# Units of the gate z placed between the pairs of query units

### What is the reference?

```python
h = rms_norm(x, g_pre)
proj = h @ w_in
qa, ka, va, za, qb, kb, vb, zb, gl = jnp.split(proj, IN_SPLITS, axis=-1)
ya = chunked_relbias_attention(qa, ka, va, rel_bias) * jax.nn.silu(za)   # 8 heads, band of 9 chunks of 64
yb = sliding_window_gqa_sinks(qb, kb, vb, sinks) * jax.nn.silu(zb)       # 8 query heads, 2 kv heads
gates = jax.nn.sigmoid(gl).reshape(b, s, 2, d)
merged = gates[:, :, 0] * (ya @ w_branch_a) + gates[:, :, 1] * (yb @ w_branch_b)
out = x + rms_norm(merged @ w_out, g_post)
```

### What was edited?

On TensorE each query pair is now followed by one quarter of z's first half; the second half follows after the fourth pair, and the first scores move from between the two halves of z to between the second and third quarter of its second half. The weights are laid out in the order in which they are used, and ScalarE and VectorE split them and do the steps on queries and z in that order.

```diff
-U_VA, U_KB, U_VB, U_KA, U_Q, U_Z, U_G, U_M, U_O, UNITS = 0, 4, 5, 6, 10, 18, 26, 42, 50, 58
+U_VA, U_KB, U_VB, U_KA, U_G, U_M, U_O, UNITS = 0, 4, 5, 6, 26, 42, 50, 58
+U_Q = (10, 13, 16, 19)
+U_Z = ((12, 15, 18, 21), (22, 23, 24, 25))
...
             def z_half(br):
-                act.wait_ge(unit_done, U_Z + 4 * br + 4)
+                act.wait_ge(unit_done, U_Z[br][-1] + 1)
...
-            for hp in range(HP):
-                split_hi(U_Q + 2 * hp + 3)
-                split_hi(U_Q + 2 * hp + 4)
-                q_high(hp)
-            for u in range(U_Q + 11, U_Z + 7):
-                split_hi(u)
-            z_half(0)
-            split_hi(U_Z + 7)
-            exps(0)
-            split_hi(U_G)
-            split_hi(U_G + 1)
+            for u in range(U_Q[0], U_G - 1):
+                split_hi(u + 3)
+                for hp in range(HP):
+                    if u == U_Q[hp] + 1:
+                        q_high(hp)
+                if u == U_Z[0][-1]:
+                    z_half(0)
+                if u == U_Z[1][1]:
+                    exps(0)
...
-            for hp in range(HP):
-                split_lo(U_Q + 2 * hp + 3)
-                q_scale(hp)
-                split_lo(U_Q + 2 * hp + 4)
-                q_low(hp)
-            for u in range(U_Q + 11, U_Z + 7):
-                split_lo(u)
-
-            dve.wait_ge(bias_ready, BIAS_OPS)
-            dve.wait_ge(dist_ready, 2)
-            dve.wait_ge(nsink_ready, 1)
-            softmax_args(0)
-            z_gate(0)
-            for u in range(U_Z + 7, U_G + 2):
-                split_lo(u)
+            for u in range(U_Q[0], U_G - 1):
+                for hp in range(HP):
+                    if u == U_Q[hp] + 1:
+                        q_scale(hp)
+                split_lo(u + 3)
+                for hp in range(HP):
+                    if u == U_Q[hp] + 1:
+                        q_low(hp)
+                if u == U_Z[0][-1]:
+                    z_gate(0)
+                if u == U_Z[1][1]:
+                    dve.wait_ge(bias_ready, BIAS_OPS)
+                    dve.wait_ge(dist_ready, 2)
+                    dve.wait_ge(nsink_ready, 1)
+                    softmax_args(0)
...
-            for hp in range(HP):
-
-                pe.wait_ge(k_done, 2 + hp // 2)
-                for br in range(2):
-                    u = U_Q + 2 * hp + br
-                    pe.wait_ge(lo_ready, u + 1)
-                    for k in range(KT):
-                        mm = three(ps[:, BANK_Q[hp], br * OWN:br * OWN + OWN], w_tile(u, k), x_cols(k, HALO), k == 0, k == KT - 1)
-                    mm.then_inc(unit_done, 1)
-
-            for br in range(2):
-                if br:
-
-                    pe.wait_ge(q_done, HP)
-                    scores_of(0)
-                else:
-
-                    pe.wait_ge(k_done, HP + 1)
-                for u in range(U_Z + 4 * br, U_Z + 4 * br + 4):
-                    pe.wait_ge(lo_ready, u + 1)
-                    for part in range(2 * TO):
-                        row_part(u, BANK_Z[br], part)
+            def q_unit(hp, br):
+                u = U_Q[hp] + br
+                pe.wait_ge(lo_ready, u + 1)
+                for k in range(KT):
+                    mm = three(ps[:, BANK_Q[hp], br * OWN:br * OWN + OWN], w_tile(u, k), x_cols(k, HALO), k == 0, k == KT - 1)
+                mm.then_inc(unit_done, 1)
+
+            def z_unit(br, quarter):
+                u = U_Z[br][quarter]
+                pe.wait_ge(lo_ready, u + 1)
+                for part in range(2 * TO):
+                    row_part(u, quarter, BANK_Z[br], part)
+
+            pe.wait_ge(k_done, 2)
+            q_unit(0, 0)
+            q_unit(0, 1)
+            pe.wait_ge(k_done, HP + 1)
+            z_unit(0, 0)
+            q_unit(1, 0)
+            q_unit(1, 1)
+            z_unit(0, 1)
+            q_unit(2, 0)
+            q_unit(2, 1)
+            z_unit(0, 2)
+            q_unit(3, 0)
+            q_unit(3, 1)
+            z_unit(0, 3)
+            z_unit(1, 0)
+            z_unit(1, 1)
+            pe.wait_ge(q_done, HP)
+            scores_of(0)
+            z_unit(1, 2)
+            z_unit(1, 3)
```

More of the change, by code:

```diff
@@ L555, in q_scale @@
                 cols = ps[:, BANK_Q[hp], :].rearrange("p (b n) -> p b n", b=2)
-                dve.wait_ge(unit_done, U_Q + 2 * hp + 2)
+                dve.wait_ge(unit_done, U_Q[hp] + 2)
                 dve.scalar_tensor_tensor(out=cols, in0=cols, scalar=HD ** -0.5,
@@ L817, in mT_tile, with row_part @@
                 return mT_hi[:, k, t * P:t * P + P], mT_lo[:, k, t * P:t * P + P]
-            def row_part(u, bank, part):
+            def row_part(u, quarter, bank, part):
                 i, t = divmod(part, TO)
-                k = 2 * ((u - U_Z) % 4) + i
+                k = 2 * quarter + i
                 mm = three(ps[:, bank + t, :], x_tile(k, TH + t), w_row(u, i), k == 0, k == KT - 1)
@@ L833, in gate_part @@
                         pe.wait_ge(gate_read, TO * (g - 1) + part + 1)
-                    row_part(u, BANK_G, part)
+                    row_part(u, (u - U_G) % 4, BANK_G, part)
             def scores_of(s):
@@ L1088, in lay_out @@
     units += [columns(w[:, c_ka + n * P:c_ka + n * P + P]) for n in range(HP)]
+    middle = {}
     for n in range(HP):
-        units += [columns(w[:, c_qa + n * P:c_qa + n * P + P]), columns(qb[:, n * P:n * P + P])]
-    units += [rows(a, i) for a in (w[:, c_za:c_za + HALF], zb) for i in range(4)]
+        middle[U_Q[n]] = columns(w[:, c_qa + n * P:c_qa + n * P + P])
+        middle[U_Q[n] + 1] = columns(qb[:, n * P:n * P + P])
+    for br, a in enumerate((w[:, c_za:c_za + HALF], zb)):
+        middle.update({U_Z[br][i]: rows(a, i) for i in range(4)})
+    units += [middle[u] for u in sorted(middle)]
     for c in (0, D, HALF, D + HALF):
```

### Where does the old version spend its time?

How to read it: one execution, slowest core, us unless ns; L and a number is a source line. 1 busy time by engine, 2 the same in 40 slices (tenths; PEclk the granted TensorE clock), 3 DMA queues, 4 the chain that set the end, 5 groups by cost and what they waited for, 6 DMA issues and landing times.

```text
span 281.3 us, 3883 instructions; the slowest of 8 cores (277.8 to 281.3 us)
## 1 busy us (share of the span) xinstructions
PE 266.6 (95%) x1519; PEld 232.6 (83%) x1519; DVE 175.4 (62%) x331; ACT 138.9 (49%) x236; POOL 26.5 (9%) x31
## 2 busy tenths in 40 slices
PE   7799999999999998779999999999999999999990
PEld 6588879988889997668898989989899788888880
DVE  1576054534457877778678585585855455878556
ACT  2467725243135766646472753835546434353430
POOL 2000110000001993001011010000000000000000
PEclk9999999999999999999999999999999999999998
DMA  6999975888579444455723223200005987542004
GB/s 132 320 323 352 344 254 130 146 188 230 208 187 337 149 149 149 152 139 168 225 84 132 77 75 122 79 28 2 0 0 145 302 295 255 202 150 75 2 0 149
DMA packets 13330, 45.39 MB, mean 161 GB/s; under 512 B 1520, under 2 KB 2544, under 8 KB 13184
## 3 DMA queue, kind: packets, MB, share of 16 engines
q1 hardware_dynamic: 11952, 39.33, 42.7%
q10 hardware_dynamic: 1360, 5.82, 8.7%
HBM read 44.07 MB, written 4.22 MB: 172 GB/s over the span
## 4 chain that ended last, share of the span: by engine, by line
PE 78%; DVE 9%; DMA 5%; ACT 4%; issue 2%; SPq 0%; POOLq 0%; POOL 0%; DVEq 0%; ACTq 0%
PE ps L795 20%; PE ps L797 20%; PE ps L796 20%; PE ps L877 5%; DVE act_lo L567 4%; ACT act_hi L369 3%; DMA w_raw<-w 2%; DMA xt_raw<-xt 2%; PE ps L846 2%; DVE w_lo L513 2%; PE ps L848 2%; PE ps L857 2%; PE ps L885 1%; PE ps L940 1%; PE ps L869 1%
## 5 line engine op out<-in xcount | busy, mean ns | idle before, releaser
L337 ACT ACTIVATE w_hi<-w_raw 128x1024 fp32r<-128x1024 f32 x57 | 60.0, 1058 | 61.5 <-PE ps L797 56.1
L513 DVE TENSOR_TENSOR w_lo<-w_raw,w_hi 128x1024 fp32r<-128x1024 f32 x57 | 70.6, 1244 | 23.0 <-ACT w_hi L337 22.6
L795 PE MATMUL ps<-w_hi,act_hi 128*128 128x512 f32 x170 | 69.1, 406 | 3.0 <-DVE w_lo L513 3.0
L797 PE MATMUL ps<-w_hi,act_lo 128*128 128x512 f32 x170 | 66.5, 391 | 0.0
L796 PE MATMUL ps<-w_lo,act_hi 128*128 128x512 f32 x170 | 66.2, 390 | 0.0
L795 PE MATMUL ps<-act_hi,w_hi 128*128 128x256 f32 (+2 forms) x144 | 44.8, 311 | 1.1 <-DVE w_lo L513 1.1
L796 PE MATMUL ps<-act_lo,w_hi 128*128 128x256 f32 (+2 forms) x144 | 44.7, 311 | 0.0
L797 PE MATMUL ps<-act_hi,w_lo 128*128 128x256 f32 (+2 forms) x144 | 44.5, 309 | 0.0
L795 PEld LDWEIGHTS ps<-w_hi,act_hi 128*128 128x128 f32 x170 | 32.0, 188 | 9.5 <-DVE w_lo L513 3.8
L797 PEld LDWEIGHTS ps<-w_hi,act_lo 128*128 128x128 f32 x170 | 31.9, 188 | 7.0
L796 PEld LDWEIGHTS ps<-w_lo,act_hi 128*128 128x128 f32 x170 | 32.0, 188 | 5.8
(11 more groups left out here) (123 smaller groups left out, 353.2 us busy)
## 6 DMA issues: line engine op xcount, KB each, us to landing
w_raw<-w SPq DMA_DIRECT2D x57, 512.0 KB, 4.5
x_sq<-x_rows SPq DMA_DIRECT2D x6, 512.0 KB, 17.5
rel_rows<-rel_line ACTq DMA_DIRECT2D x1, 3072.0 KB, 25.4
xt_raw<-xt SPq DMA_DIRECT2D x7, 384.0 KB, 11.9
bias<-rel_rows ACTq DMA_DIRECT2D x1, 2560.0 KB, 13.3
x_rows<-x_rows SPq DMA_DIRECT2D x2, 512.0 KB, 6.6
out<-out_rows SPq DMA_DIRECT2D x4, 192.0 KB, 2.0
w_raw<-w SPq DMA_DIRECT2D x2, 256.0 KB, 5.7
```

What stands on the lines that cost most here:

```text
L337: act.activation(w_hi[:, u % SLOTS, :], w_raw[:, u % RAW_SLOTS, :], ACT.Copy).then_inc(hi_ready, 1)
L513: dve.tensor_tensor(w_lo[:, u % SLOTS, :], w_raw[:, u % RAW_SLOTS, :], as_f32(w_hi[:, u % SLOTS, :]), ALU.subtract).then_inc(lo_ready, 1)
L795: pe.matmul(out_ap, lh, rh, start=start, stop=False)
L797: return pe.matmul(out_ap, ll, rh, start=False, stop=stop)
```

### What were the times without the change?

| | us |
|---|---|
| median of 3 runs | 282.59 (282.11 to 283.64) |
| the profiled execution | 283.43 |
| its span, slowest core | 281.3 |
| TensorE busy | 266.6 (95%) |
| VectorE busy | 175.4 (62%) |
| ScalarE busy | 138.9 (49%) |

### What happened to the run time?

The kernel now needs 1.3% less time.

| | kernel before | changed kernel |
|---|---|---|
| first measurement, median | 282.35 us | 279.03 us (278.70 to 279.38) |
| ratio, 95% interval | | 0.9867 (0.9836 to 0.9898) |
| measured again in another session, median | 282.31 us | 279.46 us |
| ratio, 95% interval | | 0.9901 (0.9865 to 0.9937) |
| the profiled execution | 283.43 us | 278.89 us |

The change saves 2.8 to 3.3 us by the medians, against 2.4 us that were forecast. The measurements above, and one of the other experiments, were made where TensorE was granted a clock of 0.985 of full speed and more; the four remaining experiments were run on a chip that granted 0.92 to 0.98 and on which the kernel before took 290.63 us, so each kernel is compared only with the kernel before on its own chip.

The account below looks back on a forecast made before the run. TensorE was taken to set the pace, its work unchanged and only reordered; -4.6 us of waits and refilling plus 2.2 us of late gating gave -2.4 us, or 280.3 us, range 278.7 to 282.0.

Parts of the forecast that it names:

- The gain term: At queries and z, TensorE's waits for unsplit weights (1.1 and 3.0 us) plus about 0.5 us array refill: some 4.6 us back.
- The level chain: Per query pair plus z unit: scale 0.7, copies 2.4, subtractions 2.75, two splits 2.6; 8.4 us, just level with TensorE's 8.4.
- The rival that the prediction named: VectorE's chain falls behind at each pair, weights come late again, delayed gating costs over 5 us: 284 us; slower 0.06.
- the loss at the entry into the attention steps: First turn of the probabilities waits for gating of z's second half: delayed 2.8 us, 2.2 us past the slack.
- VectorE overloaded: Per query pair, VectorE's two splits, four subtractions and scale take 6.0 us, more than TensorE's 5.6.

### Why the prediction had the way and the cause right and one term too large

**Main cause.** TensorE no longer waits for split weights while it makes queries and z. In the kernel before, each query pair held VectorE and ScalarE in a chain of 7.30 us: scale 0.70, ScalarE's copies 2.45 (behind which VectorE hides one split), subtractions 2.79, another split 1.23, and some 0.1 in hand-overs. TensorE had done a pair in 5.76 us. Over the three periods between four pairs that is 3 x (7.30 - 5.76) = 4.6 us by estimate (the first of the three, behind the keys, took 7.85 us), and it came out as three waits of TensorE for weights, 4.1 us in the record. That the chain is the cause was shown by an experiment that moved no unit: with the old order kept, and only the first two subtractions of each pair started after the first two copies, the period fell to 6.05 us, the waits for weights to 0 to 0.5 us, and the time to 278.39 us beside 282.31, ratio 0.9839 (0.9786 to 0.9892). The reordered kernel took 279.46 us in the same session.

**The gain term held.** The prediction put what the waits cost at 4.6 us: 4.1 recorded and an estimate of 0.5 for refilling the array, which no row gave. In the trace the stretch from the end of the keys to the first turn went from 56.1 to 52.9 us, with 1.5 us of a new wait inside it: 3.2 + 1.5 = 4.7 us came back. The old order with the shorter chain, which has no such new wait, took 51.5 us for the same stretch, so 4.6 us came back there. No run shows what the refilling alone costs; the two stretches show that the whole of what the waits cost was sized rightly.

**The level chain held, with nothing to spare.** The prediction reckoned that with a z unit behind each pair the chain needs 8.4 us and TensorE 8.4. The changed kernel's VectorE shows it:

```profile
99.02 0.70 DVE L557 SCALAR_TENSOR_TENSOR ps<-ps,rstd_cols 128x512 f32<-128x512 f32 x1
99.62 1.42 DVE L513 TENSOR_TENSOR w_lo<-w_raw,w_hi 128x1024 fp32r<-128x1024 f32 x1
102.23 2.80 DVE L567 TENSOR_TENSOR act_lo<-ps,act_hi 64x512 fp32r<-64x512 f32 x4 [1.19 <-ACT act_hi L371]
105.06 2.36 DVE L513 TENSOR_TENSOR w_lo<-w_raw,w_hi 128x1024 fp32r<-128x1024 f32 x2
107.45 0.70 DVE L557 SCALAR_TENSOR_TENSOR ps<-ps,rstd_cols 128x512 f32<-128x512 f32 x1
```

From scale to scale 8.43 us, and TensorE started the z units 8.50 us apart. (The first of the three periods, behind the keys, took 8.99 us, and still TensorE did not wait.) VectorE still waits 1.19 us for the copies: the change did not shorten the chain, it gave it time. The rival that the prediction named, a chain that falls behind at each pair, did not come about; in these rows TensorE's period was 0.07 us longer than the chain's.

**The step that was mis-sized: the loss at the entry into the attention steps.** The prediction took 2.2 us for it; 1.5 us was measured (1.3 to 1.6 over the cores, in two profiles). The mechanism was as told: the first scores now come two units before the end of z, and ScalarE puts the exponentials and two splits ahead of the second tanh. But the delay was overrated. Before, the tanh began 1.23 us after TensorE had gone on from z to the next scores (137.96 against 136.73), after the change 3.27 us (133.58 against 130.31): 2.04 us later, where the prediction had 2.8. The two rows of the kernel before, core 6:

```profile
136.73 0.33 PE L846 MATMUL ps<-k_a,act_hi 128*128 128x384 f32 x1
...
137.96 1.25 ACT L375 ACTIVATE z<-ps,hrstd 128x512 f32<-128x512 f32 x2
```

The gating had 0.57 us to spare before, so a delay of 2.04 leaves a wait of 1.47. What was overrated can be read backwards: with exponentials of 2.7 us and two splits of about 1.05, a delay of 2.8 us means that the exponentials begin 0.8 us before z is done. In the trace they began 1.25 us before, and they and the splits took 4.52 us together instead of 4.8. The prediction does not say how it came to its 2.8 us, so why it was too large stays open beyond that. That this order on ScalarE is the cause of the wait was shown: with one split moved ahead of the exponentials and the tanh ahead of the other split, TensorE's first turn waited for z on none of the cores (288.37 us beside 290.63 at the lower clock).

**The sum.** Predicted -4.6 + 2.2 = -2.4 us; in the traces -4.7 + 1.5 = -3.2 us; by the medians -3.3 and, measured again, -2.8 us. The first ratio, 0.9867, applied to 282.35 us is 278.6 us, just below the lower edge of the range (278.7). An uncertain loss of 2.2 us set beside a certain gain should have kept the low edge near 278: the gain stood in recorded waits, while the loss was worked out from an order of instructions that no trace had yet shown.

**A reason given beside the point.** The prediction also called VectorE overloaded, with 6.0 us of work per pair against 5.6. True, but it was not what cost the time: with the same work per pair and a shorter chain the waits all but vanished. A load 0.3 us above TensorE's costs at most about 0.9 us over three periods; the chain cost 4.6.

**The place of the scores** brings nothing by itself: moved alone, with the units in the old order, the ratio was 0.9993 (0.9962 to 1.0024), on the chip with the lower clock. With the new order of the units it is needed: with the scores put back between the halves of z, TensorE waited 3.8 us for the last subtractions, and the ratio to the kernel before was 1.0115 (1.0065 to 1.0165).

### What carries over to other kernels?

When a fast engine waits for a slower one that is not fully busy, look for the period at which one of its instructions returns in the timeline, and for the idle time inside that period: here 7.30 us with 5.97 of work. There are two cures, more time per turn of the chain (other work between) or a shorter chain (hand over in halves); here the first saved 2.8 us, after paying for a new wait of 1.5, and the second 3.9 us in the same session with one moved line. When work is put later, follow what it delays up to the next thing that the fast engine needs, and trust recorded waits more than such a count.

### What did the runs show of the hardware?

- When TensorE had stood still for 3.8 us, its granted clock fell to 0.50 (1.2 GHz) on all eight cores, on core 0 for all of the stretch from 124 to 128 us; that cost 1.6 to 3.0 us more by core, an estimate from the clock in windows of 1 us. The wait of 1.5 us in the changed kernel was followed by a clock of 1.00 (136 to 148 us).
- One chip granted 0.985 of the clock and more in the executions compared here, and the kernel before took 282.3 us; on another the clock fell to 0.81 in stretches (0.92 to 0.98 on the mean of a core, whichever kernel ran), and it took 290.6 us. The Trainium skill, in "TensorE: Matmul & The Clock Gate", Part 1, knows such a level, 13/16 of the clock (81.2%), as a limit on peak current; the traces agree with the level, and show that not every chip comes to it with this kernel. The Trainium skill has it there for a whole die; here the cores of one die differed: with only the scores moved, cores 0 and 1 were granted 0.97 over the span and cores 2 and 3 of the same die 0.94.
- ScalarE's copies and VectorE's subtractions ran side by side on one accumulator bank, in different halves of the partitions, for 1.2 us, and took 2.45 and 2.79 us as before, when they ran one after the other. The Trainium skill, in "PSUM — Partial Sum Buffer", section "PSUM bank collisions raise a hardware error", says that two engines may use one bank at once if they are in different quadrants; the run agrees.
